# Sums of squares of the preceding tiles inside the decay steps, with their reciprocal roots in two parts

## Chip, cores and metric

The kernel runs on the 8 cores of one Trainium2 chip, the same program on each, with no traffic between cores. The metric is the device time of the slowest core, in microseconds (us). Each core has TensorE (PE, matrix products into PSUM banks), VectorE (DVE), ScalarE (ACT), GpSimd (POOL) and SyncE (SP, which only issues DMAs here). Each engine works through its own instruction list in order and waits on semaphores.

## What is computed

One layer of a streaming encoder on 2048 tokens of width 1024. Two branches read the same normed input `h = rmsnorm(x)`: a gated linear attention (branch A) with a decay per key channel, and a sliding-window attention (branch B). Cut to what matters here:

```python
h = rmsnorm(x, g_pre)                                    # x * rsqrt(mean(x*x) + eps) * g_pre
q_a, k_a, v_a, lr_a, z_a, q_b, ... = split(h @ w_in)
log_a = log_sigmoid(lr_a @ w_decay_up + b_decay_up) / 16 # decay of branch A
# branch A, scan over chunks of 64 tokens:
#   b = cumsum(log_a); k_dec = k * exp(b_last - b)
#   S = S * exp(b_last) + k_dec^T v ; o = q S
# branch B: rope, scores in a window of 128, softmax with a sink, values
y = gate_a * (o_a ...) + gate_b * (o_b ...)
out = x + rmsnorm(y @ w_out, g_post)
```

The factor `rsqrt(mean(x*x) + eps)` is one number per token. The kernel doesn't scale the tokens by it; it multiplies the projected keys and decay logits by it afterwards.

## The kernel before

**Work per core.** A core owns 256 tokens (two tiles of 128; `NT` = 2). To have branch A's state at its first token, it folds up to 14 preceding tiles (`NPRE` = 14) into that state: for each it makes keys and decays, and then sums decayed keys times raw tokens. All float32 products are made of three products of a high and a low part ("hi" rounded on ACT, "lo" the remainder, on DVE or POOL).

**Order.** `PLAN` is a list of jobs written out by hand; every engine's program walks it and does its share of each job. First branch B for the own tiles (`kv` to `yB`, some 18 to 127 us of the profile), then 16 **decay steps** s = 0 to 15 (two own tiles, then the 14 preceding ones), then the remaining sums `M`, then branch A's outputs. One step is the jobs `lr(s)`, `K(s)`, `sf(s-1)`, `lg(s)` and, from s = 5 on, `M(s-5)`; step 3 also holds the second half of `yB`.

**A step, engine by engine** (in the order of each engine's list):

- PE: `K(s)` makes low-rank decay inputs (bank D0) and keys (bank K0) of the tile, `sf(s-1)` sums the log decays of the step before, `lg(s)` multiplies the low-rank inputs up to decay logits, `M` sums keys times tokens. `lg(s)` waits for DVE's copy `lrk` (L1380); `K(s+1)` needs bank K0 back from ACT's copy of `K(s)` (L1062).
- ACT: `lrk` (L1053), the hi part of the next tokens `pre_t_hi` (L946), the key copy scaled by the tile's rate `rs` (L1062, waits for `rs_ok`), `dw` (L1089), the two functions `soft` (L1066, L1067), `la_hi` (L1071, L1079), then the hi part of a row tile `row_hi` (L954).
- DVE: in `lr(s)` the low part of `lrk`; in `lg(s)` the logit `la` times the tile's rate (L1396, waits for `rs_ok`), its sign handling (L1399, L1403), the decayed keys of the step before (L1247, L1249, L1233), and the low part `la_lo` in two instructions (L1406, and L1411 for the carried total in row 0), for which `sf(s)` waits.
- POOL: `pre_t_lo` at `K(s)`, `kd_lo` at `sf`, and `row_lo` after `lg` (all L1498), each the difference of two SBUF tiles.
- SP: issues the loads of weights, tokens and rows in plan order; each issue first waits for its buffer.

**The rates of the preceding tiles.** `square_rows` (ACT, L942) squares a tile of 128 x 1024 and sums each row; the tiles come through the buffers `pre_stat`, loaded by `load_stat` (SP). Before the change all 14 are squared in pairs inside branch B, at the jobs of `STAT_JOBS`, and `rstd` (DVE, L1179) makes all 14 rates in one go at `K(0)`: three instructions for a first guess and three Newton rounds of three (L1183 to L1189), each waiting for the one ahead.

Of the kernel before, what the change touches and what calls it, by code (L numbers as in the profile page):

```python
# [196 lines left out]
        HI_BEFORE[_n], LO_BEFORE[_n] = _h or HI_BEFORE[_n], _l or LO_BEFORE[_n]  # L197


STAT_JOBS = [("qB", 0), ("qB", 1), ("zB", 0), ("SC", 2), ("SC", 3), ("mB", 0), ("mB", 1), ("yB", 0)]  # L200
NROW = 4
SUMS = [job for job, _ in PLAN if job[0] == "M"]

# [23 lines left out]
class Region:  # L227
# [11 lines left out]
    def tile(self, name, shape, dt, start=None):  # L239
        nbytes = (2 if dt == mybir.dt.bfloat16 else 4) * int(np.prod(shape[1:]))  # L240
        return self.nc.alloc_sbuf_tensor_at(name, list(shape), dt,
                                            offset=self.take(nbytes) if start is None else start)


def build(nc, xt, xn, w, wd, wlr, pos, cols, rows, mats, out):
# [4 lines left out]
    with ExitStack() as ctx:  # L250
# [23 lines left out]
        row_raw = [tile(f"row_raw{n}", [P, W], f32, row_at + 4 * K1 * n) for n in range(NROW)]  # L274
        row_lo = [tile(f"row_lo{n}", [P, W], f32r, row_at + 4 * K1 * n) for n in range(NROW)]
        row_hi = [tile(f"row_hi{n}", [P, W], f32r, row_at + 4 * K1 * n + 2 * K1) for n in range(NROW)]
        pre_stat = [tile(f"pre_stat{n}", [P, D], f32, pre_t_at + 4 * K1 * n) for n in range(2)]
        kd_at = mem.take(4 * K1 * NPRE)
        kd_f = [tile(f"kd_f{n}", [P, QK], f32, kd_at + 4 * K1 * n) for n in range(NPRE)]
        kd_lo = [tile(f"kd_lo{n}", [P, QK], f32r, kd_at + 4 * K1 * n) for n in range(NPRE)]  # L280
        kd_hi = [tile(f"kd_hi{n}", [P, QK], f32r, kd_at + 4 * K1 * n + 2 * K1) for n in range(NPRE)]
# [156 lines left out]
        def wait_full(eng, job, b):  # L438

            eng.wait_ge(full[b], FILL[job, b])  # L440

        def tile_of(s):

            return 1 + s
# [67 lines left out]
        @block.sync  # L512
        def _(sp):
            def go(dst, src, done):
                sp.dma_start(dst, src).then_inc(done, 16)

            def load_half(n):
                if n >= NRING:
                    wait_half_read(sp, n - NRING)
                go(w_raw[n % NRING][:, :, :], w[n], w_in[n % NRING])  # L520

            def load_stat(n):

                wait_full(sp, ("kv",), P1)
                if n >= 2:
                    sp.wait_ge(sq_ok, NT + 1 + n - 1)
                go(pre_stat[n % 2][:, :], xn[NT + 1 + n], pre_stat_in[n % 2])

            def load_tokens(i):

                if i == 0:
                    sp.wait_ge(sq_ok, NT + 1 + NPRE)
                elif i == 1:
                    for b in BANKS["PT", 3]:
                        wait_full(sp, ("PT", 3), b)
                else:
                    wait_full(sp, ("K", i), BANKS["K", i][0])
                go(pre_t[i % 2][0][:, :, :], xt[NT + 1 + i], pre_in[i % 2])

            def load_rows(q):  # L540

                if q >= NROW:
                    wait_rows_read(sp, q - NROW)
                else:
                    for b in BANKS["mB", 1]:
                        wait_taken(sp, ("mB", 1), b)
                ps, i = divmod(q, NPRE)
                go(row_raw[q % NROW][:, :], xn[NT + 1 + i, :, half_cols(ps)], row_in[q % NROW])

            go(col_s[:, :], cols, const_in)  # L550
            go(pos_s[:, :], pos, const_in)
            go(halo[0][:, :, :], xt[0], own_in[0])
            for o in range(2):
                k = slice(o * KH // 2, (o + 1) * KH // 2)
                go(w_raw[0][:, k, :], w[0, :, k, :], first_in[o])
            for t in range(NT):
                go(own[t][0][:, :, :], xt[1 + t], own_in[1 + t])
            load_half(1)
            load_half(2)
            load_half(3)  # L560
            for t in range(NT + 1):
                go(x_stat[t][:, :], xn[t], stat_in[t])
            go(mat_raw[:, :, :], mats, mat_in)
            for job, _ in PLAN:

                used = [] if job == ("K", 0) else chunk_halves(("K", 0) if job == ("K", NSTEP - 1) else job)
                if job == ("OT", 1):
                    load_tokens(1)
                if job == ("lr", 0):
                    load_tokens(0)  # L570
                    for q in range(NROW):
                        load_rows(q)
                if job[0] == "K" and 2 <= job[1] < NPRE:
                    load_tokens(job[1])
                if job[0] == "M" and SUMS.index(job) + NROW < 2 * NPRE:
                    load_rows(SUMS.index(job) + NROW)
                for n in used:
                    if n + NRING < len(HALVES):
                        load_half(n + NRING)
                if job == ("qB", 0):  # L580
                    go(wd_raw[:, :], wd, prep_in)
                    go(lr_raw[:, :, :], wlr, prep_in)
                    go(b_decay[:, :], rows[:, 0:QK], prep_in)
                    go(bias_b[:, :], rows[:, QK + D:QK + 2 * D], bias_b_in)
                if job in STAT_JOBS[:NPRE // 2]:
                    for o in range(2):
                        load_stat(2 * STAT_JOBS.index(job) + o)
                if job == ("zA", 0):
                    wait_rows_read(sp, 2 * NPRE - 1)
                    go(bias_a[:, :], rows[:, QK:QK + D], bias_a_in)  # L590
                if job == ("mA", 1):
                    for b in BANKS[job]:
                        wait_taken(sp, job, b)
                    go(gpost[:, :], rows[:, QK + 2 * D:QK + 3 * D], gpost_in)
                    for b in BANKS["UP", 3]:
                        wait_full(sp, ("UP", 3), b)
                    for t in range(NT):
                        go(x_end[t][:, :], xn[1 + t], x_end_in)
            for n, (t, j) in enumerate((t, j) for t in range(NT) for j in range(2)):
                sp.wait_ge(end_ok, n + 1)  # L600
                go(out[t * P:(t + 1) * P, half_cols(j)], end_raw[t][:, half_cols(j)], out_done)
            sp.wait_ge(out_done, 16 * 2 * NT)
# [301 lines left out]
        def _(act):  # L904
# [58 lines left out]
            for job, banks in PLAN:  # L963
# [6 lines left out]
                    functions(WITH_SQRT)  # L970
                for n in [n for n in HI_BEFORE if HI_BEFORE[n] == job]:
                    split_half(n)
                if job in STAT_JOBS[1:]:
                    for o in range(2):
                        square_rows(2 * STAT_JOBS.index(job) - 2 + o)
                if kind == "kv":
                    for t in range(NT + 1):
                        act.wait_ge(stat_in[t], 16)
# [75 lines left out]
                elif kind == "K":  # L1054
# [2 lines left out]
                    if 3 <= s <= NPRE:  # L1057
                        split_tokens(s - 1)
                    wait_full(act, job, banks[0])
                    act.wait_ge(rs_ok, 1 if s < NT else 2)  # L1060
                    dst = kd_own[s] if s < NT else kd_f[s - NT]
                    A(dst[:, :], bank[banks[0]][:, :], ACT.Copy, scale=rs[:, n:n + 1]).then_inc(empty[banks[0]], 1)  # L1062
                elif kind == "lg":
# [16 lines left out]
                    ins.then_inc(la_hi_ok, 1)  # L1080
                    if s < 2:
                        split_tokens(s)
                    for n in row_split(job):
                        split_rows(n)
                elif kind == "sf":
# [61 lines left out]
        def _(dve):  # L1147
# [4 lines left out]
            def link(ins):  # L1152

                seq["n"] += 1
                ins.then_inc(dve_seq, 1)
                dve.wait_ge(dve_seq, seq["n"])
# [19 lines left out]
                              as_f32(flat(w_hi[r][:, :, :])), ALU.mult, ALU.subtract)  # L1176
                ins.then_inc(w_lo_ok, 1)

            def rstd(total, scale, dst):  # L1179

                n = total.shape[-1]
                mean, t = nw[0][:, 0:n], nw[1][:, 0:n]
                link(TS(mean, total, scale, EPS, ALU.mult, ALU.add))  # L1183
                link(TS(t.bitcast(i32), mean.bitcast(i32), 1, None, ALU.arith_shift_right))
                link(TS(dst.bitcast(i32), t.bitcast(i32), -1, 0x5F3759DF, ALU.mult, ALU.add))  # L1185
                for k in range(NEWTON):
                    link(STT(t, dst, -0.5, mean, ALU.mult, ALU.mult))  # L1187
                    link(TT(t, t, dst, ALU.mult))  # L1188
                    ins = STT(dst, t, 1.5, dst, ALU.add, ALU.mult)  # L1189
                    if k < NEWTON - 1:  # L1190
                        link(ins)
                return ins

            def angles(turn):

# [70 lines left out]
            for job, banks in PLAN:  # L1266
# [109 lines left out]
                elif kind == "lr":  # L1376
# [2 lines left out]
                    high, low = slice(2 * RANK, 4 * RANK), slice(4 * RANK, 6 * RANK)  # L1379
                    TT(lrk[s % 2][low, :], bank[D0][high, 0:P], as_f32(lrk[s % 2][high, :]), ALU.subtract) \  # L1380
                        .then_inc(empty[D0], 1)
                elif kind == "lg":
                    s = job[1]
                    n = tile_of(s)
                    a, e = la[s % 2], soft[s % 3]
                    wait_full(dve, job, P0)
                    dve.wait_ge(rs_ok, 1 if s < NT else 2)
                    if s == 0:
                        dve.wait_ge(prep_in, 48)
                    if s >= 2:  # L1390
# [16 lines left out]
                    if s >= NT:  # L1407
# [2 lines left out]
                        link(ins)  # L1410
                        ins = TT(la_lo[s % 3][0:1, :], total[0:1, :], as_f32(la_hi[s % 3][0:1, :]), ALU.subtract)  # L1411
                    ins.then_inc(la_lo_ok, 1)
                elif job == ("K", 0):
                    dve.wait_ge(sq_ok, NST)
                    rstd(ssum[:, NT + 1:NST], 1.0 / D, rs[:, NT + 1:NST]).then_inc(rs_ok, 1)
                elif job == ("sf", NSTEP - 1):
                    decay_keys(job[1])
                elif kind == "M":
# [204 lines left out]
```

## Time and profile before

| | |
|---|---|
| time, median of 3 runs | 499.09 us (498.96 to 499.19) |
| profiled execution, own time | 497.44 us |
| its span, slowest core (core 1) | 495.7 us (cores: 492.4 to 495.7) |
| PE busy | 465.3 us, 94% |
| DVE, ACT, POOL busy | 318.3, 271.1, 111.8 us |
| mean granted TensorE clock, by core | 0.987 to 0.994 of full speed |

The profile lists, for one execution on the slowest core, what each engine did and what ended each of its waits. Times of the trace are from the span's start. A row of the timeline is: start, duration, engine, line, operation, output<-input, shapes, and in brackets the idle time ahead of it with what ended it. Durations of PE's products overlap, so their starts tell the pace.

### The profile page before, as it was taken

The numbers are of one execution on the slowest core, as the hardware profiler recorded it, in microseconds if no ns is written. First come the engines' busy times: TensorE is split into PE (matmuls) and PEld (weight loads), VectorE is DVE, ScalarE is ACT, GpSimd is POOL, SyncE is SP. The second block draws the span as 40 slices with busy tenths as digits, with TensorE's granted clock in tenths as the row PEclk, the third lists the DMA queues.
The fourth block names the chain that finished last, engine by engine and source line by source line (L and its number), as shares of the span: only waits on it lengthen the run. The fifth ranks groups of instructions, "written<-read, shape, count | busy, mean of one in ns | idle before, by whom it ended". The sixth has DMA issues, their size and how long they took to land. (4 is left out here: it accounts for less than half of the span.)

```text
span 495.7 us, 6823 instructions; the slowest of 8 cores (492.4 to 495.7 us)
## 1 busy us (share of the span) xinstructions
PE 465.3 (94%) x2548; PEld 384.2 (78%) x2548; DVE 318.3 (64%) x522; ACT 271.1 (55%) x500; POOL 111.8 (23%) x77
## 2 busy tenths in 40 slices
PE   1799989999999999999999979999999999999995
PEld 1788778777778877888888868888888887788884
DVE  4878768877756567777677661632652448795853
ACT  3684769967655455555555542724463355346351
POOL 0105301121012435454545424551000000000020
PEclk9989999999999999999999998999999999999999
DMA  7977965496901522322132051330553343328602
GB/s 172 336 275 208 348 223 190 120 302 232 321 16 42 159 97 70 101 87 63 65 105 86 23 213 37 112 106 1 199 183 114 141 164 124 138 86 280 243 28 86
DMA packets 17169, 73.10 MB, mean 147 GB/s; under 512 B 2160, under 2 KB 2416, under 8 KB 12016
## 3 DMA queue, kind: packets, MB, share of 16 engines
q1 hardware_dynamic: 17136, 72.66, 44.5%
q8 instruction: 21, 0.34, 0.3%
q14 instruction: 12, 0.10, 0.1%
HBM read 71.60 MB, written 1.05 MB: 147 GB/s over the span
## 5 line engine op out<-in xcount | busy, mean ns | idle before, releaser
L1167 DVE SCALAR_TENSOR_TENSOR w_lo<-w_raw,col_s,w_hi 128x512 fp32r<-128x512 f32 (+1 forms) x136 | 98.7, 789 | 33.8 <-ACT w_hi L925 33.5
L925 ACT ACTIVATE w_hi<-w_raw,col_s 128x512 fp32r<-128x512 f32 (+1 forms) x136 | 85.1, 706 | 23.6 <-DMA w_raw<-in_w 23.5
L611 PE MATMUL bank<-w_hi,own_hi 128*128 128x512 f32 (+1 forms) x240 | 94.0, 392 | 4.0 <-DVE w_lo L1167 1.9
L611 PE MATMUL bank<-w_lo,own_hi 128*128 128x512 f32 (+1 forms) x240 | 92.5, 385 | 0.0
L611 PE MATMUL bank<-w_hi,own_lo 128*128 128x512 f32 (+1 forms) x240 | 90.5, 386 | 0.0
L611 PEld LDWEIGHTS bank<-w_hi,own_hi 128*128 128x128 f32 x240 | 45.5, 190 | 14.1 <-DVE w_lo L1167 3.4
L611 PEld LDWEIGHTS bank<-w_lo,own_hi 128*128 128x128 f32 x240 | 45.6, 190 | 9.1
L611 PEld LDWEIGHTS bank<-w_hi,own_lo 128*128 128x128 f32 x240 | 45.4, 190 | 8.3
L1498 POOL TENSOR_TENSOR row_lo<-row_raw,row_hi 128x512 fp32r<-128x512 f32 x28 | 37.2, 1332 | 59.9 <-ACT row_hi L954 59.7
L1498 POOL TENSOR_TENSOR pre_t_lo<-pre_t_raw,pre_t_hi 128x1024 fp32r<-128x1024 f32 x14 | 33.9, 2425 | 47.9 <-ACT pre_t_hi L946 47.9
L611 PE MATMUL bank<-kd_hi,row_hi 128*128 128x512 f32 x112 | 44.7, 399 | 0.0
L611 PE MATMUL bank<-kd_hi,row_lo 128*128 128x512 f32 x112 | 44.6, 398 | 0.0
L611 PE MATMUL bank<-w_hi,pre_t_hi 128*128 128x512 f32 x112 | 44.6, 398 | 0.0
L611 PE MATMUL bank<-kd_lo,row_hi 128*128 128x512 f32 x112 | 44.5, 397 | 0.0
L611 PE MATMUL bank<-w_lo,pre_t_hi 128*128 128x512 f32 x112 | 43.8, 391 | 0.0
L1548 POOL TENSOR_TENSOR end_raw<-end_raw,gpost 128x512 f32<-128x512 f32 x2 | 2.6, 1287 | 142.3 <-ACT end_raw L1144 142.3
L954 ACT ACTIVATE row_hi<-row_raw 128x512 fp32r<-128x512 f32 x28 | 17.4, 624 | 24.2 <-DMA row_raw<-in_xn 24.2
L611 PE MATMUL bank<-w_hi,pre_t_lo 128*128 128x512 f32 x112 | 28.9, 400 | 0.0
L611 PEld LDWEIGHTS bank<-kd_hi,row_hi 128*128 128x128 f32 x112 | 21.8, 194 | 4.7
L611 PEld LDWEIGHTS bank<-kd_hi,row_lo 128*128 128x128 f32 x112 | 21.6, 193 | 4.7
L611 PEld LDWEIGHTS bank<-kd_lo,row_hi 128*128 128x128 f32 x112 | 21.6, 193 | 4.7
L611 PEld LDWEIGHTS bank<-w_lo,pre_t_hi 128*128 128x128 f32 x112 | 21.1, 188 | 4.1
(204 smaller groups left out, 862.4 us busy)
## 6 DMA issues: line engine op xcount, KB each, us to landing
w_raw<-in_w SPq DMA_DIRECT2D x40, 1024.0 KB, 6.4
pre_stat<-in_xn SPq DMA_DIRECT2D x14, 512.0 KB, 8.0
pre_t_raw<-in_xt SPq DMA_DIRECT2D x14, 512.0 KB, 3.5
row_raw<-in_xn SPq DMA_DIRECT2D x28, 256.0 KB, 2.6
x_stat<-in_xn SPq DMA_DIRECT2D x3, 512.0 KB, 21.1
w_raw<-in_w SPq DMA_DIRECT2D x2, 512.0 KB, 8.4
own_raw<-in_xt SPq DMA_DIRECT2D x2, 512.0 KB, 11.7
x_end<-in_xn SPq DMA_DIRECT2D x2, 512.0 KB, 8.3
```

What stands on the lines that cost most here:

```text
L611: return nc.tensor.matmul(dst, weights, moving, start=start, stop=stop)
L925: ins = A(piece(w_hi, n, k), piece(w_raw, n, k), ACT.Copy, scale=g)
L954: A(row_hi[q % NROW][:, :], row_raw[q % NROW][:, :], ACT.Copy).then_inc(row_hi_ok, 1)
L1167: ins = STT(piece(w_lo, n, k), piece(w_raw, n, k), g, as_f32(piece(w_hi, n, k)), ALU.mult, ALU.subtract)
L1498: return TT(dst, src, as_f32(high), ALU.subtract)
L1548: TT(e, e, gpost[:, half_cols(0)], ALU.mult).then_inc(norm_ok, 1)
```

## The change

The squares leave branch B. Tiles 0 and 1 are still squared at `yB`, ahead of the steps; tile s+1 is squared on ACT in `lg(s)`, for s = 1 to 12, between `la_hi` and `row_hi`. Their loads move with them: SP issues `load_stat(s+1)` at `K(s)`, ahead of that step's token load. The two `pre_stat` buffers move from the token buffers to the last two key slots; so token tile 0 is loaded at `OT`, tile 1 at `lr(0)`.

The rates are made two at a time. For tiles 0 and 1 that is at `K(0)`, as before. For each further pair the first six instructions (guess and one Newton round, `rstd_begin`) come at the end of DVE's `lg(s)` at odd s from 3 to 13, and the other six (two rounds, `rstd_end`) in `lr(s)` at even s from 4 to 14, right after `lrk`. The waits on `rs_ok` in ACT's `K` and DVE's `lg` now ask for the pair of the step's tile (`rates_before`).

```diff
-STAT_JOBS = [("qB", 0), ("qB", 1), ("zB", 0), ("SC", 2), ("SC", 3), ("mB", 0), ("mB", 1), ("yB", 0)]
...
-        pre_stat = [tile(f"pre_stat{n}", [P, D], f32, pre_t_at + 4 * K1 * n) for n in range(2)]
         kd_at = mem.take(4 * K1 * NPRE)
+        pre_stat = [tile(f"pre_stat{n}", [P, D], f32, kd_at + 4 * K1 * (NPRE - 2 + n)) for n in range(2)]
...
+        def rates_before(s):
+            return 1 if s < NT else 2 + (s - NT) // 2
...
             def load_stat(n):
-                wait_full(sp, ("kv",), P1)
-                if n >= 2:
+                if n < 2:
+                    for u in (2, 3):
+                        wait_full(sp, ("PV", u), BANKS["PV", u][0])
+                else:
                     sp.wait_ge(sq_ok, NT + 1 + n - 1)
...
                 if job == ("OT", 1):
+                    load_stat(0)
+                    load_stat(1)
+                    load_tokens(0)
+                if job == ("lr", 0):
                     load_tokens(1)
-                if job == ("lr", 0):
-                    load_tokens(0)
                     for q in range(NROW):
                         load_rows(q)
+                if job[0] == "K" and 1 <= job[1] < NPRE - 1:
+                    load_stat(job[1] + 1)
...
-                if job in STAT_JOBS[:NPRE // 2]:
-                    for o in range(2):
-                        load_stat(2 * STAT_JOBS.index(job) + o)
...
-                if job in STAT_JOBS[1:]:
+                if job == ("yB", 0):
                     for o in range(2):
-                        square_rows(2 * STAT_JOBS.index(job) - 2 + o)
+                        square_rows(o)
...
-                    act.wait_ge(rs_ok, 1 if s < NT else 2)
+                    act.wait_ge(rs_ok, rates_before(s))
...
                     if s < 2:
                         split_tokens(s)
+                    if 1 <= s < NPRE - 1:
+                        square_rows(s + 1)
                     for n in row_split(job):
                         split_rows(n)
...
+            def begin_pair_rates(m):
+                c = slice(NT + 1 + 2 * m, NT + 3 + 2 * m)
+                dve.wait_ge(sq_ok, NT + 3 + 2 * m)
+                rstd_begin(ssum[:, c], 1.0 / D, rs[:, c])
+
+            def end_pair_rates(m):
+                rstd_end(rs[:, NT + 1 + 2 * m:NT + 3 + 2 * m]).then_inc(rs_ok, 1)
...
                         .then_inc(empty[D0], 1)
+                    if s % 2 == 0 and 4 <= s <= NPRE:
+                        end_pair_rates(s // 2 - 1)
...
-                    dve.wait_ge(rs_ok, 1 if s < NT else 2)
+                    dve.wait_ge(rs_ok, rates_before(s))
...
                     ins.then_inc(la_lo_ok, 1)
+                    if s % 2 and s >= 3 and s < NPRE:
+                        begin_pair_rates(s // 2)
                 elif job == ("K", 0):
-                    dve.wait_ge(sq_ok, NST)
-                    rstd(ssum[:, NT + 1:NST], 1.0 / D, rs[:, NT + 1:NST]).then_inc(rs_ok, 1)
+                    begin_pair_rates(0)
+                    end_pair_rates(0)
```

## Rows read from the trace of the kernel before

**Rows 1.** Page, part 1: busy time, share of span and instructions of each engine.
```profile
PE 465.3 (94%) x2548; PEld 384.2 (78%) x2548; DVE 318.3 (64%) x522; ACT 271.1 (55%) x500; POOL 111.8 (23%) x77
```

**Rows 2.** Waits of PE, whole span: total us, times, longest us.
```profile
PE bank L611 <- DVE w_lo L1167: 12.5, 2, 10.6
PE bank L611 <- DVE la_lo L1411: 4.5, 2, 2.9
```

**Rows 3.** Timeline of PE in branch B: start, us, work, idle ahead.
```profile
88.61 1.15 PE L611 MATMUL bank<-vw,pt 128*64 128x64 f32 x32 [0.22 <-ACT pt L1043]
...
99.15 1.15 PE L611 MATMUL bank<-vw,pt 128*64 128x64 f32 x32 [0.47 <-ACT pt L1043]
...
107.85 1.15 PE L611 MATMUL bank<-vw,pt 128*64 128x64 f32 x32 [1.06 <-issue]
```

**Rows 4.** Timeline of ACT in branch B, ahead of PE's last wait there.
```profile
101.86 1.06 ACT L942 ACTIVATE junk<-pre_stat 128x1024 bf16<-128x1024 f32 x1 [1.50 <-DMA pre_stat<-in_xn]
...
103.96 1.06 ACT L1047 ACTIVATE obt_hi<-bank 128x512 fp32r<-128x512 f32 x2
```

**Rows 5.** Instructions on tile pre_stat: duration ns min/median/max, first and last start.
```profile
L942 ACT ACTIVATE junk<-pre_stat x14: 1038/1057/1094, 51.9 to 126.3; 128x1024 bf16<-128x1024 f32 x14
```

**Rows 6.** Timeline of PE, steps 7 and 8: lg(7), sf(7), lg(8).
```profile
207.34 0.40 PE L611 MATMUL bank<-wup,lrk 96*128 96x512 f32 x1
...
216.89 0.39 PE L611 MATMUL bank<-la_hi,mat 128*128 128x512 f32 x1
...
217.35 0.40 PE L611 MATMUL bank<-wup,lrk 96*128 96x512 f32 x1
```

**Rows 7.** Timeline of DVE from the end of lg(7) to the start of lg(8).
```profile
214.62 1.60 DVE L1411 TENSOR_TENSOR la_lo<-total,la_hi 1x512 fp32r<-1x512 f32 x1
216.26 0.28 DVE L1380 TENSOR_TENSOR lrk<-bank,lrk 32x128 fp32r<-32x128 f32 x1
217.78 0.75 DVE L1396 SCALAR_TENSOR_TENSOR la<-bank,rs,b_decay 128x512 f32<-128x512 f32 x1 [1.24 <-PE bank L611]
```

**Rows 8.** Timeline of ACT, the same stretch.
```profile
213.70 0.62 ACT L954 ACTIVATE row_hi<-row_raw 128x512 fp32r<-128x512 f32 x1
...
215.36 1.05 ACT L946 ACTIVATE pre_t_hi<-pre_t_raw 128x1024 fp32r<-128x1024 f32 x1
```

**Rows 9.** Timeline of POOL, the same stretch.
```profile
214.40 1.29 POOL L1498 TENSOR_TENSOR row_lo<-row_raw,row_hi 128x512 fp32r<-128x512 f32 x1 [2.48 <-ACT row_hi L954]
216.49 2.40 POOL L1498 TENSOR_TENSOR pre_t_lo<-pre_t_raw,pre_t_hi 128x1024 fp32r<-128x1024 f32 x1 [0.80 <-ACT pre_t_hi L946]
```

**Rows 10.** Timeline of DVE: first and last of the 12 instructions of the rates.
```profile
134.62 0.17 DVE L1183 TENSOR_SCALAR nw<-ssum 128x14 f32<-128x14 f32 x1
...
136.93 0.18 DVE L1189 SCALAR_TENSOR_TENSOR rs<-nw,rs 128x14 f32<-128x14 f32 x1
```

**Rows 11.** Timeline of DVE in branch B: a small instruction with two SBUF inputs.
```profile
107.67 0.85 DVE L1357 TENSOR_TENSOR share<-den,se 128x8 f32<-128x8 f32 x1
```

**Rows 12.** Timeline of POOL: beside rows 11, and right behind `row_lo` in step 5.
```profile
107.23 1.27 POOL L1529 TENSOR_TENSOR ob<-ob,sb 128x512 f32<-128x512 f32 x1 [15.31 <-DVE ob L1362]
...
186.05 2.84 POOL L1498 TENSOR_TENSOR pre_t_lo<-pre_t_raw,pre_t_hi 128x1024 fp32r<-128x1024 f32 x1
```

**Rows 13.** Stretches of 20 us: busy of PE, PEld, DVE, ACT, POOL; clock, DMA share, GB/s.
```profile
20.00:40.00 20.00, 18.10 (x84) 15.09 (x84) 16.86 (x55) 17.20 (x29) 1.22 (x2) 0.91 0.74 253
...
180.00:200.00 20.00, 18.36 (x97) 14.84 (x96) 14.92 (x19) 11.41 (x19) 10.33 (x6) 1.00 0.23 68
...
280.00:300.00 20.00, 17.11 (x79) 13.72 (x78) 13.37 (x17) 10.43 (x17) 6.66 (x6) 0.89 0.40 145
300.00:320.00 20.00, 20.00 (x85) 16.38 (x84) 6.28 (x7) 7.99 (x15) 9.23 (x8) 0.94 0.26 81
```

**Rows 14.** Timeline of ACT's copy of K(4), and of PE's sf(4).
```profile
177.53 0.69 ACT L1062 ACTIVATE kd_f<-bank,rs 128x512 f32<-128x512 f32 x1 [0.69 <-PE bank L611]
...
186.69 0.50 PE L611 MATMUL bank<-la_hi,mat 128*128 128x512 f32 x1 [1.64 <-DVE la_lo L1411]
```

More of the change, by code:

```diff
@@ L529, in load_tokens @@
             def load_tokens(i):
-                if i == 0:
-                    sp.wait_ge(sq_ok, NT + 1 + NPRE)
-                elif i == 1:
+                if i < 2:
                     for b in BANKS["PT", 3]:
@@ L1177, in split_half, with newton, rstd_begin @@
                 ins.then_inc(w_lo_ok, 1)
-            def rstd(total, scale, dst):
+            def newton(mean, t, dst):
+                link(STT(t, dst, -0.5, mean, ALU.mult, ALU.mult))
+                link(TT(t, t, dst, ALU.mult))
+                return STT(dst, t, 1.5, dst, ALU.add, ALU.mult)
+            def rstd_begin(total, scale, dst):
                 n = total.shape[-1]
@@ L1185, in rstd, with rstd_end @@
                 link(TS(dst.bitcast(i32), t.bitcast(i32), -1, 0x5F3759DF, ALU.mult, ALU.add))
[L1186 to L1192, printed above, removed]
+                link(newton(mean, t, dst))
+            def rstd_end(dst):
+                mean, t = nw[0][:, 0:dst.shape[-1]], nw[1][:, 0:dst.shape[-1]]
+                for _ in range(NEWTON - 2):
+                    link(newton(mean, t, dst))
+                return newton(mean, t, dst)
+            def rstd(total, scale, dst):
+                rstd_begin(total, scale, dst)
+                return rstd_end(dst)
+            def begin_pair_rates(m):
[4 more added lines that the diff above has]
+                rstd_end(rs[:, NT + 1 + 2 * m:NT + 3 + 2 * m]).then_inc(rs_ok, 1)
             def angles(turn):
```

## The prediction, made before the changed kernel was run

> **What bounds the kernel now.** I read the busy shares first, then PE's waits, then PE's timeline around each wait, and last the other engines beside it. PE is busy for 465 of 495.7 us [rows 1]; so time can only come from its gaps, or go into new ones. PE's longest gaps lie at the start and at the decay sums [rows 2]. Three small ones lie in branch B, where the squares are now: 0.22, 0.47 and 1.06 us [rows 3]. In a steady decay step (from step 5 on) PE has no gap: `lg(7)` starts at 207.34 and `lg(8)` at 217.35, 10.01 us later [rows 6], and in between DVE runs a chain that ends just in time. Its last link before PE's need, `lrk(8)`, is done at 216.54; PE comes for it at 217.35. So a steady step has 0.8 us to spare on DVE [rows 6, 7]. `la_lo(7)`, done at 216.22, is 0.67 us ahead of `sf(7)`.
>
> **Branch B: what is removed.** 12 of the 14 squares leave it, at 1.06 us of ACT each [rows 5]; the two at `yB` stay. Rows 3 show what that is worth. Two gaps end on ACT's copy `pt`, which stands in ACT's list behind squares. Ahead of the third, ACT waits 1.50 us for a tile's load, squares it at 101.86 and only then reaches the copies of `OT` at 103.96, on which DVE's share of the last `pt` follows [rows 4]. With ACT some 3 us earlier, all three gaps close: 0.22 + 0.47 + 1.06 = 1.75 us. Bounds: 0, if DVE is late anyway, and 3, if a few tenths more go elsewhere in the branch. I take **-1.75**. The loads: twelve leave SP's queue in branch B; the three issued at `OT` (tiles 0 and 1, one token tile) replace as many of the same size at the same place, so nothing is later there.
>
> **Decay steps: ACT and SP.** Each of the steps 1 to 12 gets a square of 1.06 us. In steady state it goes between `la_hi` and `row_hi`, so `row_hi` starts at 214.76 instead of 213.70 and ends at 215.37; `pre_t_hi`, which starts at 215.36 now, comes 0.1 us later [rows 8]. PE doesn't notice. SP issues `load_stat(s+1)` at the end of step s-1, some 10 us before ACT needs it, while the DMA share there is a quarter [rows 13]; `load_tokens` and `load_rows` behind it wait for PE anyway, and their tiles are needed a step later. I take nothing for ACT and SP. One side effect is a gain for DVE: `row_lo` on POOL starts later, too, and that matters below.
>
> **Decay steps: DVE.** Making the rates took 12 instructions from 134.62 to 137.11, 0.21 us apart [rows 10]; at `K(0)` that stays, since two columns cost what fourteen do. New are 12 instructions for each of six pairs. The first six (1.25 us) come right behind `la_lo(s)` at odd s, **ahead of `lrk(s+1)`**; the other six right behind `lrk`, ahead of `la(s+1)`. Behind the first part wait DVE's `lrk` and so PE's `lg(s+1)`, with all of PE's list behind it.
>
> If they ran at 0.21 us each, they would fit. But nine of the 12 read two SBUF tensors, and the trace shows what happens to such an instruction beside POOL: `share`, of 8 columns, lasted 0.85 us instead of some 0.17 [rows 10, 11], and ended at 108.52, when POOL's `ob` ended (108.50) [rows 12]. `la_lo(7)` at 214.62 shows the same: 1.60 us, ending 0.53 after `row_lo` ended at 215.69 [rows 7, 9]. `lrk` and `la`, with one input in PSUM, keep 0.28 and 0.75 us beside POOL [rows 7, 9]. And the one that waits comes next: POOL's `pre_t_lo` at 186.05 was held 0.44 us (2.84 instead of 2.40) by a DVE instruction that had waited for the `row_lo` before it [rows 9, 12].
>
> Now step 7 after the change. `la_lo(7)` in row 0 starts at 214.62; `row_lo` now runs only from 215.46 to 216.75 (`row_hi` ends 1.06 later), so `la_lo` isn't held and is done at about 215.3. The first three small instructions, of one input, follow to 215.9. The fourth has two inputs and waits for `row_lo` until 216.75. `pre_t_lo` is ready by then (its `pre_t_hi` is done at 216.5) and takes the next turn: 216.87 to 219.27. The fifth and sixth run after that, to 219.6; `lrk(8)` is done at 219.9. PE came for it at 217.35: **a stall of 2.6 us**. The second part, with POOL idle, ends at 221.1, so `la(8)` starts 0.8 us after PE's logits are there. Step 8 holds no first part and its `la_lo` isn't held by `row_lo`, so it catches up: nothing more is lost. The first parts at s = 5, 7, 9, 11 and 13 meet this (at 13, without a square, `la_lo` is held as before and the first part meets `pre_t_lo` alone, which also ends at the same place of the step): 5 x 2.6 = **+13.0**.
>
> The trace has no single-input instruction of this kind beside a POOL one. The Trainium skill, "SBUF — State Buffer", section "Who interferes with whom", says that `tensor_scalar` on SBUF operands, too, can take both ports and then excludes GpSimd, for the whole instruction. By that the second instruction would wait for `row_lo`, the third for `pre_t_lo`, and four would be left at 219.3: 3.0 us of stall instead of 2.6, or 2 us more in sum.
>
> The pair of s = 3 and 4 differs: `yB` stands in step 3, so the first part is hidden. The second part meets `pre_t_lo`, and the rates come some 2.7 us late for ACT's copy of `K(4)` (177.53 [rows 14]). Step 4 has no sums `M` after it, so PE needs that bank for `K(5)` at once and stalls 2.7 us; of that, 1.64 us replace its present wait at `sf(4)` [rows 14]. **+1.1.**
>
> **The clock.** Stalls of this size can cost more. PE's wait of 1.9 us near the start (12.5 less 10.6) and that of 2.9 behind the last step [rows 2] were followed by the clock's lower level, 1.2 GHz: means of 0.91, 0.89 and 0.94 over 20 us [rows 13] are 3.6, 4.4 and 2.4 us at that level, about half of which is lost, 1.8 us after the first wait and 3.4 less what fell into the wait, some 2.9, after the second. The wait of 1.64 us ahead of 186.69 kept 2.4 GHz (1.00 for 180 to 200 [rows 13, 14]). Six new stalls of 2.6 to 2.7 us lie between: 0 to 2.9 each; I take 1.6, a little under the nearer price, as some will go without. **+9.6**, bounds 0 and 17.4.
>
> **Sum:** 13.0 + 1.1 + 9.6 - 1.75 = +21.95. The profiled execution took 497.44 us (span 495.7), 1.65 under the median; I put the difference on the median: 499.09 + 21.95 = **521.0 us**. Own range of this case: 499.1 + 14.1 - 3 = 510 to 499.1 + 14.1 + 17.4 - 0 = 531.
>
> **Rivals.** (a) The small instructions are not held, because something so short slips in between. Then the first part ends at 216.55, `lrk(8)` at 216.85, still 0.5 us ahead of PE; the second part puts `la(8)` 0.3 us later, which the unheld `la_lo` (0.9 us) gives back. Only branch B's gain is left: 499.1 - 1.75 = 497.3, faster. For it: PE's gaps in rows 3 are real. Against: rows 11, of 8 columns. It decides at 1.6 us: if the first part takes DVE longer than that from the end of an unheld `la_lo`, PE stalls. (b) Only `row_lo` holds them and the rest gets through ahead of `pre_t_lo`: `lrk` at 217.65, 0.3 us late, five times: 499.1 + 1.5 - 1.75 = 498.9, no change. Against: POOL had its next instruction waiting, and its turn came [rows 12]. (c) The stalls come but the clock stays up: 499.1 + 14.1 - 1.75 = 511.4. For it: the 1.64 us of rows 14; against: the 1.9 us. (d) The squares' loads come late and ACT holds the steps up: a few us in all, about 503. Against: the idle DMA queues.
>
> **How the numbers follow.** Forecast 0.68, (a) 0.12, (b) 0.05, (c) 0.10, (d) 0.05. A measurement of this kernel can tell about 0.2% (1 us) from no change. Faster: (a) and a little of (b), 0.13; same: the rest of (b), 0.04; slower 0.83. From 503 to 531 lie nearly all of the forecast, (c) and half of (d), 0.8.
>
> **What would show it.** Right: PE waits of 2.5 to 3 us at `lg(6)`, `lg(8)`, ..., `lg(14)` put down to DVE's `lrk`; instructions of the rates that last 1 to 2.4 us and end with a POOL one; a wait of ACT's `K(4)` copy for the rates; stretches at 1.2 GHz behind the stalls; L1411 down to about 0.7 us in steps 2 to 12; the three gaps of branch B gone. Wrong: all 12 instructions at 0.2 us each beside POOL, or PE without gaps in the steps.

## The result, and the profile after

The changed kernel takes **519.1 us** (median of 9 runs, 517.73 to 520.83) against 498.8 us of the kernel before on the same chip (median of 8): a ratio of **1.041, 95% interval 1.0391 to 1.0429**. I had predicted 521.0 in a range of 503 to 531. Some executions fall into a slower state with a lower clock, two of the kernel before among them (532 and 552 us), and all times and ratios here leave these out. The profiled execution took 518.67 us, its span is 516.9 us, on core 2; that of before was 497.44 with a span of 495.7, on core 1. The spans differ by 21.2 us.

The page's busy shares, which answer to [rows 1]:

```profile
PE 473.7 (92%) x2548; PEld 389.2 (75%) x2548; DVE 337.3 (65%) x594; ACT 270.5 (52%) x500; POOL 111.4 (22%) x77
```

PE runs the same 2548 instructions and is busy for 8 us more. DVE has 72 more instructions, the six new pairs of 12. PE's waits, over the whole span (total us, times, longest), which answer to [rows 2]:

```profile
PE bank L615 <- DVE lrk L1405: 16.7, 6, 3.7
PE bank L615 <- DVE w_lo L1173: 12.4, 2, 10.3
PE bank L615 <- DVE la_lo L1438: 2.9, 1, 2.9
PE bank L615 <- ACT kd_f L1066: 2.6, 1, 2.6
```

Before, PE waited for `lrk` once:

```profile
PE bank L611 <- DVE lrk L1380: 1.2, 1, 1.2
```

Now this wait is the largest of the kernel, six times and 16.7 us in all, and a wait for ACT's copy `kd_f` is new. The timeline of PE has them one by one, with the idle time ahead of each in brackets:

```profile
133.63 0.50 PE L615 MATMUL bank<-wup,lrk 96*128 96x512 f32 x1 [3.62 <-DVE lrk L1405]
...
180.23 0.69 PE L615 MATMUL bank<-pre_t_hi,wlr_s 128*64 128x128 f32 x8 [2.58 <-ACT kd_f L1066]
...
201.56 0.50 PE L615 MATMUL bank<-wup,lrk 96*128 96x512 f32 x1 [3.71 <-DVE lrk L1405]
...
225.80 0.50 PE L615 MATMUL bank<-wup,lrk 96*128 96x512 f32 x1 [2.33 <-DVE lrk L1405]
...
298.39 0.79 PE L615 MATMUL bank<-wup,lrk 96*128 96x512 f32 x1 [2.32 <-DVE lrk L1405]
```

They are `lg(0)`, `K(5)`, `lg(6)`, `lg(8)` and `lg(14)`; `lg(10)` and `lg(12)` waited 2.33 us each. What DVE does at the end of step 7, ahead of `lg(8)`; this answers to [rows 7]:

```profile
220.58 0.68 DVE L1438 TENSOR_TENSOR la_lo<-total,la_hi 1x512 fp32r<-1x512 f32 x1
221.19 0.15 DVE L1194 TENSOR_SCALAR nw<-ssum 128x2 f32<-128x2 f32 x1
221.37 0.17 DVE L1195 TENSOR_SCALAR nw<-nw 128x2 int32<-128x2 int32 x1
221.57 1.15 DVE L1196 TENSOR_SCALAR rs<-nw 128x2 int32<-128x2 int32 x1
222.76 2.28 DVE L1186 SCALAR_TENSOR_TENSOR nw<-rs,nw 128x2 f32<-128x2 f32 x1
225.07 0.16 DVE L1187 TENSOR_TENSOR nw<-nw,rs 128x2 f32<-128x2 f32 x1
225.26 0.16 DVE L1188 SCALAR_TENSOR_TENSOR rs<-nw,rs 128x2 f32<-128x2 f32 x1
225.46 0.28 DVE L1405 TENSOR_TENSOR lrk<-bank,lrk 32x128 fp32r<-32x128 f32 x1
```

and POOL beside it, which answers to [rows 9]:

```profile
221.39 1.31 POOL L1527 TENSOR_TENSOR row_lo<-row_raw,row_hi 128x512 fp32r<-128x512 f32 x1 [3.52 <-ACT row_hi L958]
222.66 2.35 POOL L1527 TENSOR_TENSOR pre_t_lo<-pre_t_raw,pre_t_hi 128x1024 fp32r<-128x1024 f32 x1
```

Four of the six small instructions last 0.15 to 0.17 us. The third ends at 222.72, 0.02 us after POOL's `row_lo` (222.70); the fourth ends at 225.04, 0.03 after `pre_t_lo` (225.01). They hold `lrk` up, and PE stands behind it.

The clock, by stretches of 20 us on the slowest core (columns as in [rows 13]):

```profile
120.00:140.00 20.00, 16.38 (x86) 13.15 (x85) 12.50 (x26) 9.49 (x14) 0.00 (x0) 0.91 0.90 283
...
180.00:200.00 20.00, 17.62 (x97) 13.80 (x97) 16.00 (x21) 12.30 (x22) 9.04 (x6) 1.00 0.34 116
...
220.00:240.00 20.00, 17.67 (x87) 14.15 (x86) 14.52 (x27) 10.55 (x19) 8.60 (x5) 0.91 0.28 92
```

0.91 stands in each stretch from 200 to 280, and 0.93 to 0.95 from 280 to 340. From 120 to 340 the shortfalls of all eleven stretches sum to 0.62 x 20 = 12.4 us, against 0.17 x 20 = 3.4 before: 9.0 us more.

Where the 21.2 us arise, from PE's starts on the two slowest cores (before, after): `lg(0)` 134.65, 133.63 (-1.0); `lg(6)` 197.32, 201.56 (+4.2); `lg(14)` 277.43, 298.39 (+21.0); `sf(15)` 296.18, 318.69 (+22.5); end +21.2. So 16.7 us come between `lg(6)` and `lg(14)`: a pair of steps takes 24.2 us there instead of 20.0.

### The profile page after: what moved, and what is told of

Its sections match the earlier page's. It is cut to its first block and busy times, and to the rows that moved or that the text cites. A ratio compares the mean times of both kernels' runs of the same rounds, so it can differ in the third digit from the quotient of the medians.

```text
span 516.9 us, 6891 instructions; the slowest of 8 cores (510.2 to 516.9 us)
## 1 busy us (share of the span) xinstructions
PE 473.7 (92%) x2548; PEld 389.2 (75%) x2548; DVE 337.3 (65%) x594; ACT 270.5 (52%) x500; POOL 111.4 (22%) x77
## 5 line engine op out<-in xcount | busy, mean ns | idle before, releaser
L1173 DVE SCALAR_TENSOR_TENSOR w_lo<-w_raw,col_s,w_hi 128x512 fp32r<-128x512 f32 (+1 forms) x136 | 99.8, 797 | 31.7 <-ACT w_hi L929 31.5
L929 ACT ACTIVATE w_hi<-w_raw,col_s 128x512 fp32r<-128x512 f32 (+1 forms) x136 | 85.1, 706 | 25.2 <-DMA w_raw<-in_w 25.1
L615 PE MATMUL bank<-kd_hi,row_hi 128*128 128x512 f32 x112 | 47.2, 422 | 0.0
L615 PE MATMUL bank<-kd_hi,row_lo 128*128 128x512 f32 x112 | 47.0, 420 | 0.0
L615 PE MATMUL bank<-kd_lo,row_hi 128*128 128x512 f32 x112 | 46.6, 416 | 0.0
L1527 POOL TENSOR_TENSOR kd_lo<-kd_f,kd_hi 128x512 fp32r<-128x512 f32 x14 | 18.1, 1290 | 44.3 <-DVE kd_hi L1274 44.3
L615 PEld LDWEIGHTS bank<-kd_hi,row_lo 128*128 128x128 f32 x112 | 23.2, 207 | 5.4
L615 PEld LDWEIGHTS bank<-kd_hi,row_hi 128*128 128x128 f32 x112 | 23.3, 208 | 5.2
L615 PEld LDWEIGHTS bank<-kd_lo,row_hi 128*128 128x128 f32 x112 | 23.1, 206 | 5.3
```

The lines of the kernel that those rows point to most:

```text
L615: return nc.tensor.matmul(dst, weights, moving, start=start, stop=stop)
L929: ins = A(piece(w_hi, n, k), piece(w_raw, n, k), ACT.Copy, scale=g)
L1173: ins = STT(piece(w_lo, n, k), piece(w_raw, n, k), g, as_f32(piece(w_hi, n, k)), ALU.mult, ALU.subtract)
L1527: return TT(dst, src, as_f32(high), ALU.subtract)
```

## Experiments

The kernel before took 496.9 to 498.8 us in the sets of runs below, so each run is judged by its ratio to the kernel before, timed beside it.

**1. The small instructions alone, squares unmoved.** The kernel before gets six, and six more, of the same small instructions at the two places; nothing else changes.

```diff
+def extra_round():
+    link(STT(t, dst, -0.5, mean, ALU.mult, ALU.mult))
+    link(TT(t, t, dst, ALU.mult))
+    link(STT(dst, t, 1.5, dst, ALU.add, ALU.mult))
+def extra_begin():
+    link(TS(mean, ssum[:, NT + 1:NT + 3], 1.0 / D, EPS, ALU.mult, ALU.add))
+    link(TS(t.bitcast(i32), mean.bitcast(i32), 1, None, ALU.arith_shift_right))
+    link(TS(dst.bitcast(i32), t.bitcast(i32), -1, 0x5F3759DF, ALU.mult, ALU.add))
+    extra_round()
+def extra_end():
+    extra_round()
+    extra_round()
...
+    if s % 2 == 0 and 4 <= s <= NPRE:      # behind lrk(s)
+        extra_end()
...
+    if s % 2 and s >= 3 and s < NPRE:      # behind la_lo(s)
+        extra_begin()
```

> The kernel before, with the squares left in branch B and all rates made at K(0), and twelve more DVE instructions of the change's kinds and sizes on scratch columns at the change's two places (six at the end of lg(s) for odd s, six behind lrk for even s). Theory (POOL's row_lo and pre_t_lo hold the small instructions in front of lrk back): stalls of about 2.7 us at lg(6), lg(8) to lg(14) and some 1.7 us more at sf(4), 15 us in all, and about as much clock loss as in the changed kernel, some 8 us: 519 to 525 us, with no squares moved at all. Rival (their number costs, 0.2 us each): stalls of 0.4 at lg and 0.2 at sf for each of five pairs, no clock loss: 502 to 503. Rival (the squares on ACT did it): 499.

Measured: 519.13 us, ratio 1.0416 (1.0352 to 1.048): the whole loss, without a square moved. DVE and, below it, POOL, at the end of step 7:

```profile
219.90 1.60 DVE L1430 TENSOR_TENSOR la_lo<-total,la_hi 1x512 fp32r<-1x512 f32 x1
221.43 0.15 DVE L1202 TENSOR_SCALAR nw<-ssum 128x2 f32<-128x2 f32 x1
221.61 0.17 DVE L1203 TENSOR_SCALAR nw<-nw 128x2 int32<-128x2 int32 x1
221.82 2.27 DVE L1204 TENSOR_SCALAR nw<-nw 128x2 int32<-128x2 int32 x1
```

```profile
221.69 2.37 POOL L1519 TENSOR_TENSOR pre_t_lo<-pre_t_raw,pre_t_hi 128x1024 fp32r<-128x1024 f32 x1 [0.73 <-ACT pre_t_hi L946]
```

Here `la_lo` is held by `row_lo`, as before the change, and one small instruction by `pre_t_lo`: it ends at 224.09, `pre_t_lo` at 224.06. PE waits 2.33 us for `lrk` at each of `lg(8)`, `lg(10)`, `lg(12)` and `lg(14)`; at `lg(6)` it doesn't wait, but 1.18 us at `sf(6)` behind it. So the loss needs no square.

The way there differs a little. From `lg(3)` to `lg(8)` this run loses 6.9 us on the kernel before, the changed kernel 9.0 (PE's starts on the slowest cores: 165.05 to 217.35 before, 165.81 to 225.05 here, 164.53 to 225.80 changed); from `lg(8)` to `lg(14)` both take 72.6 us. The changed kernel comes 1.3 us earlier to `lg(3)`, so the times end up alike.

**2. As many memsets.** The 12 instructions of run 1 become 12 memsets of the same two columns.

```diff
+def extra_begin():
+    for _ in range(6):
+        link(V.memset(nw[0][:, 0:2], 0.0))
+def extra_end():
+    extra_begin()
```

> As e1_rates_alone, at the same two places and in the same number, each waiting for the one ahead, but every added instruction is a memset of two columns, which reads nothing from SBUF. Theory (they are held because they read SBUF beside POOL): no hold, each about 0.2 us, lrk 0.4 us late in five pairs: 501 to 503 us, no clock loss. Rival (any chain of small instructions in front of lrk is that slow, or the chain of waits is): as e1_rates_alone, 519 to 525.

Measured: 498.8 us, ratio 1.0004 (0.9977 to 1.003), under the range that I gave. DVE, and POOL beside it:

```profile
218.05 0.71 DVE L1196 MEMSET nw<- 128x2 f32 x6
218.80 0.29 DVE L1387 TENSOR_TENSOR lrk<-bank,lrk 32x128 fp32r<-32x128 f32 x1
219.15 0.69 DVE L1196 MEMSET nw<- 128x2 f32 x6
```

```profile
218.38 2.40 POOL L1509 TENSOR_TENSOR pre_t_lo<-pre_t_raw,pre_t_hi 128x1024 fp32r<-128x1024 f32 x1 [0.82 <-ACT pre_t_hi L946]
```

Six take 0.7 us, less than I had put, and fit into the 0.8 us that DVE has to spare; the second six run wholly inside `pre_t_lo`, and neither side is held. So it isn't the number of instructions. What the held ones have and these lack is an input in SBUF; but a memset is also another operation and shorter, and reading alone was not varied.

**3. Both parts behind `lrk`.** PE's `lg` no longer stands behind any of them.

```diff
     if s % 2 == 0 and 4 <= s <= NPRE:
+        begin_pair_rates(s // 2 - 1)
         end_pair_rates(s // 2 - 1)
...
-    if s % 2 and s >= 3 and s < NPRE:
-        begin_pair_rates(s // 2)
```

> The changed kernel with all twelve instructions of a pair behind lrk(s) at even s, none in front of it. Theory: PE's wait for lrk at lg goes in all five pairs. The twelve are still held by row_lo and pre_t_lo, so la(s) starts some 3.2 us late; 1.1 us of it comes back inside the step, and PE waits about 1.4 us at K(s+1) or sf(s) instead of 2.3 at lg. A wait of 1.4 us leaves the clock up. 504 to 507 us. Rival (the hold has nothing to do with lrk's place, all that counts is DVE's sum): no change from the changed kernel, 519.

Measured: 516.04 and 517.2 us, ratio 1.036 (1.0294 to 1.0426). A miss. The waits of PE:

```profile
PE bank L615 <- ACT kd_f L1066: 13.4, 6, 3.3
PE bank L615 <- DVE w_lo L1173: 11.7, 3, 9.6
PE bank L615 <- DVE la_lo L1439: 4.5, 3, 2.9
...
PE bank L615 <- DVE lrk L1405: 2.4, 1, 2.4
```

The waits for `lrk` in the steps are gone. ACT's copy of `K`, for which PE waited once in the changed kernel, now has six waits. DVE and ACT behind `lrk(8)`:

```profile
222.28 0.89 DVE L1194 TENSOR_SCALAR nw<-ssum 128x2 f32<-128x2 f32 x1
223.20 2.32 DVE L1195 TENSOR_SCALAR nw<-nw 128x2 int32<-128x2 int32 x1
```

```profile
227.58 0.69 ACT L1066 ACTIVATE kd_f<-bank,rs 128x512 f32<-128x512 f32 x1 [4.71 <-DVE rs L1188]
```

The first of the chain is held by `row_lo`, the second by `pre_t_lo`; the rates are ready at 227.49, ACT's copy waits 4.71 us for them, and PE for the bank that it frees. I had judged the place by one reader, `lrk`; the result of the rates has another, just as urgent.

**4. PE kept busy through the wait.** Nine further products, whose result is overwritten, stand ahead of PE's wait for `lrk` at `lg(6)`, `lg(8)`, ..., `lg(14)` of the changed kernel.

```diff
-    wait_taken(pe, ("lr", s), D0)
     dst = take(job, P0)
+    if s % 2 == 0 and 6 <= s <= NPRE:
+        for k in range(9):
+            mm(dst[:, :], own[0][1][:, k % KH, :], w_hi[HALF_OF["kA"] % NRING][:, k % KH, :])
+    wait_taken(pe, ("lr", s), D0)
```

> The changed kernel, with nine extra products (2.0 us, into the bank that lg overwrites, so the result is the same) on PE ahead of its wait for lrk at lg(6), lg(8) to lg(14). Theory (a stall costs its own length and, through the clock's lower level after it, some 1.5 us more): the waits for lrk shrink to about 0.3 us each, the stalls' own 13 us stay as extra products, the stretches at 1.2 GHz between 200 and 300 us go: 510 to 513 us. Rival (no clock cost, all is waiting): 519, as the changed kernel.

Measured: 513.19 and 515.17 us, ratio 1.0311 (1.024 to 1.0382), 0.2 and 2.2 us above the range that I gave. PE at `lg(8)`, and one stretch of the clock:

```profile
221.16 2.20 PE L615 MATMUL bank<-w_hi,own_hi 128*128 128x512 f32 x9
224.39 0.50 PE L615 MATMUL bank<-wup,lrk 96*128 96x512 f32 x1 [1.02 <-DVE lrk L1408]
```

```profile
220.00:240.00 20.00, 18.98 (x100) 15.39 (x99) 16.24 (x27) 9.97 (x17) 9.83 (x6) 1.00 0.33 111
```

Forty-five more products make the kernel about 5 us faster than the changed one: the granted clock is 1.00 in every stretch from 200 to 300. But a pair of steps still takes 23.36 us (`lg(8)` at 224.39, `lg(10)` at 247.75), only 0.85 less than in the changed kernel. At the full clock PE arrives earlier and waits longer, 2.20 + 1.02 = 3.2 us: what sets the pair is DVE's chain. (Ahead of these stretches the clock fared worse here: behind PE's wait of 2.58 us at `K(5)` it was 0.92 from 180 to 200.)

**5. Both parts in DVE's own gap.** In `lg`, DVE waits 1.36 us for ACT's `la_hi`, and POOL has just ended `kd_lo`. The first part goes there at even s, the second at odd s; each tile is squared one step earlier, so that its sum is there in time.

```diff
-    if job[0] == "K" and 1 <= job[1] < NPRE - 1:
-        load_stat(job[1] + 1)
+    if job[0] == "K" and job[1] < NPRE - 2:
+        load_stat(job[1] + 2)
...
-    if 1 <= s < NPRE - 1:
-        square_rows(s + 1)
+    if s < NPRE - 2:
+        square_rows(s + 2)
...
+    if 2 <= s < NPRE:                       # ahead of the wait for la_hi
+        (end_pair_rates if s % 2 else begin_pair_rates)(s // 2)
```

(The two calls at the old places go.)

> The changed kernel, with the rates' two parts moved to the place in lg(s) where DVE waits 1.36 us for la_hi and POOL has nothing to do: the first part at even s from 2 to 12, the second at odd s from 3 to 13; each tile is squared one step earlier (tile s+2 in lg(s)). Theory (hold by POOL; the squares on ACT cost nothing): all twelve at 0.2 us, no wait for lrk from lg(6) on, no clock loss there; the branch B gain of some 2 us stays, and la_lo, no longer beside row_lo, takes 0.9 us off the wait at sf(4): 495 to 497 us, faster than before. Rival (the squares and their loads in the steps cost as well): 500 or more, with waits on ACT.

Measured: 499.5 us, ratio 1.0026 (1.0007 to 1.0044): 19 of the 20 us are back, but the gain that I expected is not there. DVE in the gap of step 6, where none of the small instructions is held:

```profile
207.12 0.16 DVE L1194 TENSOR_SCALAR nw<-ssum 128x2 f32<-128x2 f32 x1
...
208.11 0.16 DVE L1188 SCALAR_TENSOR_TENSOR rs<-nw,rs 128x2 f32<-128x2 f32 x1
208.61 0.69 DVE L1433 TENSOR_TENSOR la_lo<-la,la_hi 128x512 fp32r<-128x512 f32 x1 [0.34 <-ACT la_hi L1083]
```

Part of what is left arises at step 1, on ACT and, behind it, on PE:

```profile
142.29 1.06 ACT L946 ACTIVATE junk<-pre_stat 128x1024 bf16<-128x1024 f32 x1 [1.04 <-DMA pre_stat<-in_xn]
```

```profile
144.06 1.84 PE L615 MATMUL bank<-col_s,la 128*128 128x2 f32 x8 [2.24 <-DVE lrk L1405]
```

Tile 2's square waits for its load, ACT's half of `lrk(1)` stands behind it, and the clock of 140 to 160 us is 0.83.

Another part comes from the squares themselves. ACT's square delays `row_hi`, POOL's `row_lo` ends later, `pre_t_lo` follows at once, and it now runs beside DVE's `soft` of the next step:

```profile
211.42 2.40 POOL L1525 TENSOR_TENSOR pre_t_lo<-pre_t_raw,pre_t_hi 128x1024 fp32r<-128x1024 f32 x1
```

```profile
211.94 2.43 DVE L1424 SCALAR_TENSOR_TENSOR soft<-la 128x512 f32<-128x512 f32 x1
```

From step 5 on, `soft` takes 2.2 to 2.4 us behind each step with a square (steps 5 to 12) and 0.97 and 0.86 behind the two without (13 and 14); before, its median was 0.86. From `lg(5)` to `lg(15)` PE takes 102.5 us here, 100.2 before: 2.3 us more. That it is `soft` which sets this pace is argued from the trace; no run moves it alone.

**6. The same, with a token tile loaded later.** `load_tokens(0)` goes from `OT` to `lr(0)`, to shorten the queue ahead of `yB`'s last weights.

```diff
     load_stat(1)
-    load_tokens(0)
 if job == ("lr", 0):
+    load_tokens(0)
     load_tokens(1)
```

> As e5_in_the_gap, with token tile 0 loaded at lr(0) as token tile 1, so that two and not three tiles of 512 KB go ahead of the weights for the second half of yB. Theory: those weights land some 1.5 us sooner, so DVE makes their low part and then lrk(0) sooner, and PE's wait at lg(0) shrinks by up to 1.5 us where it is one: 0 to 1.5 us under e5_in_the_gap. Rival (the wait at lg(0) hangs on something else): as e5_in_the_gap.

Measured: 501.01 to 503.84 us, ratio 1.0088 (1.0056 to 1.0119): slower than run 5, against the expectation. The token tile then stands ahead of tile 2's load, which was the late one already; that this is the cause wasn't shown, and the next two runs take tile 2 out of the way.

**7 and 8. Tile 2 squared a step later; and then the token tile again.** Both parts stand in the gap. The squares: tile 2 in `lg(1)`, tiles 3 and 4 in `lg(2)`, from then on tile s+2 in `lg(s)`. Run 8 adds the edit of run 6.

```diff
+def squared_in(s):
+    return [] if s < 1 or s >= NPRE - 2 else [2] if s == 1 else [3, 4] if s == 2 else [s + 2]
...
+    if s == 3:
+        begin_pair_rates(1)
+        end_pair_rates(1)
+    elif 4 <= s < NPRE:
+        (end_pair_rates if s % 2 else begin_pair_rates)(s // 2)
```

> Both parts stand in the la_hi gap of lg as in the run that put them there, where nothing was held and DVE's chain never made PE wait in the steps but at step 1, behind tile 2's square on ACT, whose load had not landed (ACT waited 1.04 us, PE 2.24 us, and the clock of 140 to 160 us was 0.83). Here tile 2 is squared one step later, in lg(1), and tiles 3 and 4 in lg(2), so that no square waits for its load. Theory (the cost of moving the squares is the place of the roots and the landing of the first loads, nothing else): 494 to 497 us, 500.35 less the 2.24 us and about 3 us of clock. Rival (squares and loads inside the steps cost by themselves): 499 us or more.

> As the run beside it, but the load of token tile 0 is issued at lr(0), so that two and not three 512-KB tiles stand ahead of the last of yB's weights. Theory (the wait at lg(0) for lrk(0), 1.4 to 3.6 us on the slower cores of the changed kernel, is the late landing of those weights behind the tiles): 0 to 1.5 us below the run beside it. Rival (the landing is not set by these tiles): the same as it or slower.

Measured: run 7 497.3 us, ratio 1.0016 (1.0001 to 1.0031); run 8 **494.9 us, ratio 0.997 (0.9954 to 0.9987)**, both beside 496.9 us of the kernel before. Run 7 is 0.3 us above the range that I gave, and that on a set where the kernel before is 2 us faster than in the result. Its wait at step 1 is gone and the clock there 1.00, but in the ratio it gains only 0.1% on run 5, less than the intervals can tell: its slowest core, 5, waits 2.98 us at `lg(0)`, and `lg(5)` to `lg(15)` takes 102.4 us, as in run 5. So the rival, that the squares cost in the steps by themselves, is partly right. In run 8 that wait is small on all cores (PE of its slowest core, 6):

```profile
130.26 0.50 PE L620 MATMUL bank<-wup,lrk 96*128 96x512 f32 x1 [0.47 <-DVE lrk L1410]
```

So the number of tiles ahead of the weights has a say in that wait, and run 8 is some 2.3 us faster than run 7, somewhat more than I gave it. Run 8 beats both kernels, the one before by 0.3%; its steps cost the same 2.3 us as in run 5.

**9. The changed kernel with that edit alone** (the diff of run 6).

> The changed kernel with nothing altered but that the load of token tile 0 is issued at lr(0), so that two and not three 512-KB tiles stand ahead of the last of yB's weights. Theory (the wait at lg(0) on the slower cores of the changed kernel is the late landing of those weights): that wait goes, the stalls of 2.3 us in the five steps and that at K(5) stay, and the time is 1 to 3.5 us below the changed kernel's 519.1, at a ratio of 1.034 to 1.040. Rival (the landing is not set by the tiles ahead): the changed kernel's 1.041, with a wait at lg(0) of up to 3 us on some core.

Measured: 516.9 us, ratio 1.0376 (1.0335 to 1.0418). The longest wait at `lg(0)` on any core is 1.28 us (core 0); in the changed kernel it was 3.62 (core 2). The stalls in the steps are as they were (3.71, then 2.33 to 2.35). The intervals of this run and the changed kernel overlap: by the trace the theory holds, by the time alone it can't be told.

## Why the prediction was right, and where it wasn't

**The mechanism: right, and shown.** POOL holds small DVE instructions for the rest of its own, `lrk` stands behind them, and PE behind `lrk`. Run 1 has the loss without the rest of the change, run 2 has the place and the number with memsets, which aren't held, and run 5 has the instructions without POOL beside them. Rivals (a) and (b) fall with the two held instructions, (d) with run 1.

**"The fourth has two inputs and waits for `row_lo`": wrong by one.** The third did, a TENSOR_SCALAR with one input. In run 3 the first of the chain was held, 0.89 us. The Trainium skill, "SBUF — State Buffer", "Who interferes with whom", lets such an operation take the port pair that it shares with GpSimd, and says that "Issue order, not op shape, decides who blocks". The trace agrees: all the TENSOR_SCALARs held in these runs (0.84 to 2.34 us) started within a POOL instruction. The second one of the changed kernel started at 221.37, 0.02 us ahead of `row_lo`, and kept 0.17 us. The forecast of DVE's end was little touched, since a hold that comes one instruction sooner or later shifts 0.2 us: in the first of these pairs, from the end of `la_lo(5)` (197.06) to the end of `lrk` (201.50) it took 4.4 us, against 4.6 by my working.

**"Step 8 ... catches up: nothing more is lost": DVE catches up, but more is lost.** In the changed kernel DVE waits 2.01 us for PE's logits at `la(7)`, `la(9)`, `la(11)` and `la(13)`, so it has caught up by the odd steps. What I missed is `soft` in those steps, and that made the stall too small. With the square ahead of it, `row_lo` ends later and `pre_t_lo` follows at once, beside `soft` of the next step (run 5). DVE's and POOL's rows in step 5:

```profile
188.76 2.42 DVE L1426 SCALAR_TENSOR_TENSOR soft<-la 128x512 f32<-128x512 f32 x1
```

```profile
188.24 2.40 POOL L1527 TENSOR_TENSOR pre_t_lo<-pre_t_raw,pre_t_hi 128x1024 fp32r<-128x1024 f32 x1
```

In the kernel before, `soft` took 0.86 us in the median. So DVE comes to the end of step 5 late: PE asks for `lrk(6)` 0.8 us after `la_lo(5)` (197.85 against 197.06), not 2.05 as I had it from step 7 of the kernel before. Hence 3.71 us at `lg(6)`, where I had 2.6. In the later pairs PE, at its lower clock, comes later to `lg(7)`; `pre_t_lo` is nearly over by then, `soft` is back at 0.86 us, and the wait at the pair's end is 2.33. In run 4, at the full clock, `soft` is held (step 7; steps 9, 11 and 13 alike):

```profile
212.37 1.57 DVE L1429 SCALAR_TENSOR_TENSOR soft<-la 128x512 f32<-128x512 f32 x1
```

These 0.7 us come on top of the 2.6. The squares so have a part in the size of the stall, but the loss as a whole is there without them: in run 1 `row_lo` holds `la_lo` instead.

**Stalls, 5 x 2.6 = 13.0, and the clock, +9.6: the sum fits, its two terms don't.** The five waits sum to 3.71 + 3 x 2.33 + 2.32 = 13.0, and the shortfall of the clock is 9.0 us, so both seem to hit. They don't add up in that way, and that the time came out within 2 us is in part luck. A pair takes 24.21 us, that is 4.2 more than before: 2.33 of waiting and 1.9 of a slower PE. In run 4, at the full clock, it still takes 23.36, 3.3 more (2.6 and the 0.7 of `soft`). So, by run 4, DVE's chain costs some 3.7 + 4 x 3.3 = 17 us, not 13, and the clock on top some 5 (run 4's gain), not 9.6; a slow PE merely fills part of the time in which it would wait. Rival (c), 511.4, took the same mistaken stall without the clock; run 4, which has the clock without the loss, gave 513 to 515.

**The pair of s = 3 and 4, +1.1: right.** ACT's copy waits for the rates, PE waits 2.58 us at `K(5)` (I had 2.7), and the wait of 1.64 at `sf(4)` [rows 14] is gone: +0.94. On core 2 the clock stayed at 1.00 behind it, which was luck: in the same execution, behind the same wait, it was 0.93 from 180 to 200 on cores 1 and 5.

**Branch B, -1.75, and "nothing is later there": half wrong.** The three gaps of [rows 3] are gone; the first and the last two of these four products, in PE's timeline after:

```profile
79.24 1.15 PE L615 MATMUL bank<-vw,pt 128*64 128x64 f32 x32
...
96.80 1.15 PE L615 MATMUL bank<-vw,pt 128*64 128x64 f32 x32
...
104.38 1.15 PE L615 MATMUL bank<-vw,pt 128*64 128x64 f32 x32
```

From the first to the last it is 25.1 us; before it was 27.1 (80.75 to 107.85), so 2.0 us are won here. PE asks for `lrk(0)` 2.4 us earlier (a mean over the cores of 129.86 us against 132.27, start less wait). But on four cores the last of `yB`'s weights land hardly earlier than before: ACT waits for them and begins their split at 127.5 to 129.0 us, where it had begun at 128.0 to 130.4 on the six cores that waited. On the slowest core:

```profile
129.03 1.91 ACT L935 ACTIVATE w_hi<-w_raw 128x2048 fp32r<-128x2048 f32 x1 [3.78 <-DMA w_raw<-in_w]
```

PE then waits 3.62 us at `lg(0)` (core 2) and 1.36 to 2.84 on the three others; on the remaining four, where the split began by 125.2, it doesn't wait. Before, the wait was at most 1.67. On the core that ends last, most of the gain is gone. Run 8 beside run 7 shows that the tiles queued ahead of these weights take part in it, and the trace of run 9 agrees. I had counted the loads that take each other's place, and not that PE would come sooner for the weights behind them.

**ACT and SP at nothing: right for the loads that were in time, wrong for the squares.** I had moved `row_lo` only as a gain for `la_lo`, and not asked what `pre_t_lo` would then stand beside. With everything else out of the way, in runs 5, 7 and 8, that is, by the trace, the 2.3 us from `lg(5)` to `lg(15)`. Run 5 also shows the price of a load that isn't in time: 2.24 us and the clock after it.

## What to carry to other kernels

Before small DVE instructions on SBUF are moved into a step, lay POOL's timeline beside their new place: they cost what is left of POOL's instruction, not their own 0.2 us, and a POOL instruction that follows at once holds the next of them again. The same goes for work that only delays POOL, as the squares on ACT did. A gap where DVE waits for another engine while POOL is idle takes the same twelve for nothing; look for it ahead of a place that is merely early enough, and name every reader of the result. When work ahead of a stage gets shorter, ask which load the stage will then wait for.

## What the runs showed of the hardware

I had not expected three things. A memset of two columns takes some 0.12 us and isn't held beside POOL (run 2), where a TENSOR_SCALAR of the same two columns was held for up to 2.34 us. Forty-five products of no use made a kernel some 5 us faster, by keeping PE at 2.4 GHz through its waits. And the length of a wait of PE doesn't fix the clock after it: 2.58 us at `K(5)` of the changed kernel were followed by 1.00 from 180 to 200 on core 2 and by 0.93 on cores 1 and 5; behind the last step, 2.89 us were followed by 0.95 from 320 to 340 in the changed kernel, and 2.88 in run 8 by 1.00 from 280 to 340.
